# A decoder layer on eight cores: where the next group's projection matmuls stand among the attention units

## The edit

Two lines of TensorE's quota are edited. In groups with n % 4 of 0 or 1 the quota that is reached at the end of the stick-breaking units falls from 228 to 180 side matmuls, and in the units after them it grows by 12 a unit instead of 4. Groups 2, 3, 6 and 7 keep their quotas. The order of the side matmuls among themselves, their number and their operands stay.

```diff
     WHOLE = 228
+    LATER = [48, 48, 0, 0]
 
     def place(n):
         return 22 if n == 3 else 0
...
             if i < after_sb[n]:
-                quota = -(-(WHOLE if n + 1 < NQ else 233) * live(n, i + 1) // live(n, after_sb[n]))
+                quota = -(-((WHOLE if n + 1 < NQ else 233) - LATER[n % NG]) * live(n, i + 1) // live(n, after_sb[n]))
             else:
-                quota = WHOLE + 4 * (i - after_sb[n] + 1)
+                quota = WHOLE - LATER[n % NG] + (12 if LATER[n % NG] else 4) * (i - after_sb[n] + 1)
```

## The program it belongs to

```python
def reference(x, mem, positions, ...):           # D_MODEL 1024, SEQ 2048, DEPTH 1
    h = rms_norm(x, ln_mix_pre)
    proj = einsum('bsd,de->bse', h, w_in)
    c_q, c_kv, k_r, sb_qkv, q_m, gate_logits = split(proj, IN_SPLITS)
    # (A) latent attention, 8 heads: q, k_nope, v from normalised low-rank c_q, c_kv, rotary key shared
    o_mla = causal_softmax_attention(q_full, k_full, v_mla, 96 ** -0.5)
    # (B) stick-breaking attention, 8 heads of 64
    z = einsum('bqhd,bkhd->bhqk', sq, sk) * 64 ** -0.5
    log_keep = where(strict, log_sigmoid(-z), 0)
    log_a = log_sigmoid(z) + reverse_exclusive_cumsum(log_keep)
    o_sb = einsum('bhqk,bkhd->bqhd', where(strict, exp(log_a), 0), sv)
    # (M) cross-attention of 4 heads of 128 into 256 memory tokens
    o_mem = memory_cross_attention(q_m, mem_k, mem_v, 128 ** -0.5)
    merged = sum(sigmoid(gate_i) * (o_i @ w_branch_out[i]) for i in (mla, sb, mem))
    x = x + rms_norm(merged @ w_out, ln_mix_post)
    u = square(relu(rms_norm(x, ln_mlp_pre) @ w_mlp_up))
    return x + rms_norm(u @ w_mlp_down, ln_mlp_post)
```

## Where the time went without the edit

| | |
|---|---|
| time, median of 3 runs | 3154.61 us |
| profiled execution, its own time | 3144.87 us |
| span of the profiled core (8 cores: 3123.1 to 3143.3) | 3143.3 us |
| TensorE busy | 2841.8 us, 90% |
| ScalarE busy | 1729.4 us, 55% |
| VectorE busy | 1258.0 us, 40% |
| GpSimd busy | 509.6 us, 16% |
| chain that ended last, by engine | PE 77%, ACT 7%, issue 6%, DVE 5%, DMA 4% |

### Profiler output for the unedited kernel

How to read it: one execution, slowest core, us unless ns; L and a number is a source line. 1 busy time by engine, 2 the same in 40 slices (tenths; PEclk the granted TensorE clock), 3 DMA queues, 4 the chain that set the end, 5 groups by cost and what they waited for, 6 DMA issues and landing times.

```text
span 3143.3 us, 49067 instructions; the slowest of 8 cores (3123.1 to 3143.3 us)
## 1 busy us (share of the span) xinstructions
PE 2841.8 (90%) x15856; PEld 1399.0 (45%) x15856; DVE 1258.0 (40%) x2222; ACT 1729.4 (55%) x2634; POOL 509.6 (16%) x488
## 2 busy tenths in 40 slices
PE   5688889799887879989989999999999999999997
PEld 2333333333333333333334444444566666666665
DVE  6545444343345435333313333334333333333432
ACT  2257889999856688989983333333232332333322
POOL 1110011000010201000114444444210010110101
PEclk9799999999989999989999999999999999999999
DMA  8654457142434934303357222225501010010100
GB/s 151 135 110 84 85 83 94 46 80 34 94 71 94 130 75 75 61 17 47 47 104 153 87 91 92 93 93 189 201 28 55 28 55 28 28 55 28 41 28 28
DMA packets 113776, 245.12 MB, mean 78 GB/s; under 512 B 8960, under 2 KB 44928, under 8 KB 111488
## 3 DMA queue, kind: packets, MB, share of 16 engines
q0 software_dynamic: 58560, 107.20, 21.7%
q1 hardware_dynamic: 54976, 134.79, 13.1%
HBM read 276.00 MB, written 73.14 MB: 111 GB/s over the span
## 4 chain that ended last, share of the span: by engine, by line
PE 77%; ACT 7%; issue 6%; DVE 5%; DMA 4%; POOL 0%; DVEq 0%; POOLq 0%; ACTq 0%; SPq 0%
PE ps L1518 14%; PE ps L1550 14%; PE ps L1224 9%; PE ps L369 7%; PE ps L1228 5%; PE ps L549 4%; PE ps L1209 4%; PE ps L545 4%; PE ps L532 3%; PE ps L503 3%; PE ps L496 3%; PE ps L523 2%; PE ps L378 2%; DMA t_wch<-w 2%; ACT t_aT L682 2%
## 5 line engine op out<-in xcount | busy, mean ns | idle before, releaser
L1518 PE MATMUL ps<-t_h2T,t_wup 128*128 128x256 bf16 x4096 | 523.0, 273 | 0.5 <-ACT t_rl L1571 0.5
L1571 ACT ACTIVATE t_rl<-ps 128x256 bf16<-128x256 f32 x512 | 194.4, 383 | 590.1 <-PE ps L1518 572.6
L1550 PE MATMUL ps<-t_wdn,t_uT 128*128 128x512 bf16 x2048 | 517.1, 379 | 0.0
L1518 PEld LDWEIGHTS ps<-t_h2T,t_wup 128*128 128x128 bf16 x4096 | 399.4, 98 | 138.8 <-issue 0.7
L1634 DVE TENSOR_TENSOR t_uT<-t_rl 128x256 bf16<-128x256 bf16 x512 | 213.7, 425 | 571.0 <-ACT t_rl L1571 550.2
L700 ACT ACTIVATE t_ef<-ps 128x1024 f32<-128x1024 f32 (+2 forms) x320 | 288.3, 901 | 182.1 <-PE ps L496 180.7
L369 PE MATMUL ps<-t_hT,t_wch 128*128 128x512 bf16 (+1 forms) x1408 | 351.4, 384 | 38.8 <-DMA t_wch<-w 13.4
L682 ACT ACTIVATE t_aT<-ps 128x1024 bf16<-128x1024 f32 (+1 forms) x352 | 300.7, 908 | 37.0 <-PE ps L503 20.9
L1224 PE MATMUL ps<-t_hTc,t_wg 128*128 128x512 bf16 x1344 | 317.5, 379 | 1.8 <-DMA t_wg<-wg 1.8
L1265 ACT ACTIVATE t_gt<-ps,t_cols 128x512 f32<-128x512 f32 x168 | 115.2, 687 | 362.5 <-PE ps L1224 357.1
L680 ACT ACTIVATE t_aT<-ps 128x1024 bf16<-128x1024 f32 (+2 forms) x320 | 288.9, 903 | 32.1 <-PE ps L549 31.1
(11 more groups left out here) (140 smaller groups left out, 3007.8 us busy)
## 6 DMA issues: line engine op xcount, KB each, us to landing
t_wch<-w POOLq DMA_DIRECT2D x144, 256.0 KB, 5.1
t_rx<-x SPq DMA_DIRECT2D x32, 512.0 KB, 5.9
out<-t_rx SPq DMA_DIRECT2D x32, 512.0 KB, 3.1
t_x<-out SPq DMA_DIRECT2D x16, 1024.0 KB, 5.1
out<-t_x SPq DMA_DIRECT2D x16, 1024.0 KB, 4.0
t_og<-oscr SPq DMA_DIRECT2D x8, 1536.0 KB, 12.3
t_wch<-wlow POOLq DMA_DIRECT2D x40, 256.0 KB, 5.3
t_xs<-x SPq DMA_DIRECT2D x16, 512.0 KB, 8.9
```

The source lines that it names most:

```text
L1518: m = e.matmul(ps[:, slot, 0:UT], wup[f // 4][:, k, (f % 4) * 128:(f % 4 + 1) * 128], h2T[n % 2][:, k, :], start=k == 0, stop=k == 7)
L1550: m = e.matmul(ps[:, 4 + z, :], uT[j % NU_T][:, tb * 128:(tb + 1) * 128], wdn[f // 4][:, f % 4, half * 512:(half + 1) * 512], start=f == 0 ...
```

## A guess before measuring

TensorE's in-order stream was taken to pace the stick-breaking units, ScalarE's the memory units. Net -5.3 us in group 0 and -1 us in group 1, twice, make 12.6 us off 3154.6 us: forecast 3142 us, range 3128 to 3156 us.

## Timing with the edit

The kernel needs nearly the same time, 0.46% less.

The changed kernel takes 3134.85 us against 3153.99 us before; the ratio is 0.9954, with a 95% interval of 0.994 to 0.9968, so it is 14.5 us faster (0.0046 x 3153.99). The two times are medians over all ten runs of each kernel, and the ratio leaves out the runs in which the cores of a die ran slower at a lower granted clock. Its profile has a span of 3140.8 us on the slowest core (3103.3 us on the fastest), with TensorE busy 91% and ScalarE 55% of it.

The account below looks back on a forecast made before the run.

Parts of the forecast that it names:

- All moved matmuls stand in the memory units, none in the latent ones.: After the stick-breaking units: 48 side matmuls, 12 a step, all placed in the four memory units; 10.6 us of TensorE.
- Group 0: 10.6 us out, 5.3 us in, net -5.3 us.: Group 0: stick-breaking units lose nearly all 10.6 us; 5.3 us of memory-stretch idle absorbs half, and that stretch grows 5.3 us.
- Group 1: 8.5 us out because ScalarE is close behind, 7.5 us in, net -1 us.: Group 1: stick-breaking gives back 8.5 us, ScalarE being closer behind; memory stretch has 3 us idle, some 7.5 us go in.
- Groups 4 and 5 repeat groups 0 and 1.: Second batch: groups 4 and 5 gain as groups 0 and 1 do, 2 x 6.3 = 12.6 us in all.
- The strongest way to the other side: Memory units: exponentials and bank releases follow the added matmuls, all 10.6 us added, group 1 gives back 5 us; about 3166 us.

## Looking back

### Why the prediction was right in its sum, and which steps missed

The forecast was 3142 us, 12.6 us less; the kernel became 14.5 us faster (ratio 0.9954, 0.994 to 0.9968). **The main cause** is the forecast one: in four groups 44 matmuls, 9.7 us at 0.22 us each, left stick-breaking stretches that TensorE paces and went to memory units that ScalarE paces, where TensorE had been idle for 4.5 of 10.7 us. Summed over the stages, as means over the cores of the two profiled executions, the stick-breaking stretches lost 32.9 us and the memory stretches gained only 15.3 us, since TensorE there went from 58% busy (6.20 of 10.73 us) to fully busy (14.69 of 14.69 us). With 20 matmuls moved instead of 44, the memory stretches did not grow at all; with twice the quota moved they grew by 80.4 us and the gain by stage fell to 10.3 us. With the 44 matmuls beside latent units instead, the stick-breaking stretches lost the same, 33.3 us, but the latent ones grew by 23.5 us.

The Trainium skill says in "Perfetto Trace Analysis", section "Optimization Strategy", that where a kernel's most-contended engine changes over time, interleaving those regimes may help. This case agrees: the gain was 14.2 us by stage.

- *All moved matmuls stand in the memory units, none in the latent ones.* Right, but they are 44 and not 48, since the side work ended at 224, before the quota of 228 was reached; so 9.7 us and not 10.6.
- *Group 0: 10.6 us out, 5.3 us in, net -5.3 us.* Measured -8.9 and +4.0, and -1.4 us in the latent stretch: net -6.3 us. The size holds: the 44 matmuls added 8.5 us of busy time to the memory stretch, of which 4.5 us fell into idle time. The 1.4 us were not in the forecast.
- *Group 1: 8.5 us out because ScalarE is close behind, 7.5 us in, net -1 us.* This step failed, in both terms and in its reason. Measured -3.7 us, +3.6 us, and +2.2 us in the latent stretch, a net loss of 2.1 us. The memory stretch filled as in group 0. The 7.5 us came from 48 matmuls and from 3 us of idle time, read from 9 us of an 11 us stretch at a granted clock of 0.81; on the two cores whose clock was 1.00 in the whole stretch, TensorE was busy 6.30 of 10.91 us, so idle for 4.6 us. The stick-breaking stretch gave back little because the lower quota slowed the low-rank products (the matmuls that make this group's latent queries, keys and values) at its start: that part went from 25.2 to 29.9 us on the mean of the cores, with more waits for VectorE's evictions and a granted clock of 0.83 instead of 0.90. With the old pace kept for the first 44 side matmuls alone, the stretch fell from 102.7 to 98.5 us, 8.0 us below the kernel before, while ScalarE did the same work (78 us). So most of the 8.5 us was there to be had, and ScalarE did not hold the stretch: with twice the quota moved it even fell to 91.2 us.
- *Groups 4 and 5 repeat groups 0 and 1.* Wrong for group 5, whose stick-breaking stretch lost 11.0 us where group 1 lost 3.7. Before the change it was 8.3 us longer than that of group 1, because weight chunks came late behind transfers on the same queue that convert the MLP weights (TensorE waited up to 7.9 us for the chunks); with these conversions moved one group later, and nothing else, it took 106.4 us, as group 1. With the change the wait fell to 2.9 us at most, probably since a lower rate of side matmuls asks for chunks less often. With the conversions moved, the change saves only 4.8 us there, so the rest of the 11.0 us hung on the late chunks. Group 4 gained 3.6 us net where 5.3 were forecast, as its latent stretch grew by 1.8 us.
- *The sum had no term for the latent units.* Missed: they grew by 3.4 us in sum, 4.8 us of it in groups 1, 4 and 5. The weight loads that move with the matmuls, and the conversions behind them, meet the loads of x tiles (tiles of the layer's input) in the memory stretch; on the slowest core, in group 1, a tile landed after 17.0 us instead of 4.4 us, and TensorE stood for 4.93 us. With the later set of conversions out of the way, the latent stretch of group 4 took 26.9 us instead of 29.7, and no core waited there. In group 1 the size of this cost is not settled: its latent stretch took 45.1 us in the changed kernel, and 43.1 and 42.3 us in two other kernels with the same loads there, against 43.0 before.

So the sum came out as close as it did by luck, because misses cancelled: group 1 was 3 us worse than forecast (+2.1 against -1) and group 4 some 2 us worse, group 5 some 5 us better (-6.3 against -1) and group 0 1 us better. The late chunks helped the change in group 5 and the late x tiles hurt it; with the later set of conversions moved, both shrank, and the change was worth 13.5 us by stage, about the same. Whether its time is the same there is open: the ratio of the two timed kernels gives 7 us, with intervals too wide to decide.

The strongest way to the other side, that nothing would be absorbed, did not come: 9.7 us of matmuls cost 3.6 to 4.0 us in each memory stretch.

### What to carry to other kernels

Move work of the pacing engine to where it idles, and count that idle time stretch by stretch: here the move was free up to it (20 matmuls into 4.5 us), and beyond it the time came back. When a quota is lowered, look at what stands first in it: a part that waits for other engines between its matmuls and now runs slower can eat the gain (here 4 us in group 1), and it can be left at its pace. That has to be looked at group by group: in groups 0 and 4 the same part did not get longer (some 21 us before, some 19 after). And look at which loads are tied to the matmuls that move, since they move too, and may meet others.

### What the runs showed of the hardware

A transfer's time depends on what else is under way: the same 512 KB load of x tiles through SyncE's queue landed after 4.4 us in one memory stretch and 17.0 us in another, where GpSimd's queue was converting weights and loading chunks (DMA share 0.43 and 0.96 in the two stretches). The Trainium skill states, in "Trainium Kernel Development and Optimization", section "Key Constraints", that transfers issued from SyncE's, ScalarE's and GpSimd's queues run on the same 16 DMA engines and interleave; the trace agrees, with these numbers.

TensorE's granted clock, whose levels are 1.2 and 2.4 GHz, fell without long gaps. At the start of group 1's stick-breaking stretch it stood at the lower level, in the kernel before as in the changed one (0.50 on the slowest core of each, for the first 3 us), and rose. In the changed kernel it then fell a second time, though no gap of TensorE in the low-rank part was over 1.8 us on any core. On the slowest core TensorE had been busy for 1.28 of 3 us shortly before:

```profile
246.24:249.24 3.00, 2.90 (x13) 1.27 (x13) 0.56 (x4) 2.48 (x4) 0.00 (x0) 0.50 0.50 175
...
252.24:255.24 3.00, 1.28 (x7) 0.39 (x4) 2.23 (x6) 2.69 (x3) 0.53 (x1) 1.00 0.01 3
...
258.24:261.24 3.00, 2.76 (x7) 0.76 (x5) 1.92 (x4) 2.20 (x3) 0.00 (x0) 0.57 0.00 0
```

This second fall shows on all eight cores of the changed kernel in group 1, on four of the kernel before and on one with the old pace kept. In the kernel before, the low-rank part took about 1 us more on the four cores that had it (25.7 to 26.0 us against 24.8).

Where matmuls were put beside the latent units, the clock there was 0.98 instead of 0.88 on the mean of the cores in group 4, and 9.7 us of work lengthened that stretch by 4.7 us; idle time that was filled has its part in this too.
